# Layer 0 of a two-layer trunk: six buffers for the gMLP's z tiles, its spatial mix moved behind v groups, and the last retention pairs moved between gate units

**Trace summary.** How to read it: one execution, slowest core, us unless ns; L and a number is a source line. 1 busy time by engine, 2 the same in 40 slices (tenths; PEclk the granted TensorE clock), 3 DMA queues, 4 the chain that set the end, 5 groups by cost and what they waited for, 6 DMA issues and landing times.

```text
span 688.3 us, 12477 instructions; the slowest of 8 cores (685.0 to 688.3 us)
## 1 busy us (share of the span) xinstructions
PE 644.3 (94%) x4367; PEld 383.7 (56%) x4367; DVE 366.5 (53%) x816; ACT 300.4 (44%) x515; POOL 44.4 (6%) x87
## 2 busy tenths in 40 slices
PE   0699999879899999999999999999999999999995
PEld 0245645436566655665665656666665656444584
DVE  0273545564384546766998215665557666411234
ACT  0745745437443468777221213111268777510111
POOL 1000000100000000000100000010000000000000
PEclk9889999999999999999999999999999999999998
DMA  8999997742689999697799999899784668550013
GB/s 227 147 167 203 221 202 118 105 94 79 117 138 159 171 165 171 113 158 129 109 159 171 172 169 170 151 168 169 111 149 87 122 93 153 93 92 1 1 47 137
DMA packets 17931, 93.03 MB, mean 135 GB/s; under 512 B 2384, under 2 KB 5840, under 8 KB 8144
## 3 DMA queue, kind: packets, MB, share of 16 engines
q0 software_dynamic: 11088, 78.78, 69.6%
q1 hardware_dynamic: 6784, 13.48, 6.1%
HBM read 165.78 MB, written 5.24 MB: 248 GB/s over the span
## 4 chain that ended last, share of the span: by engine, by line
PE 90%; ACT 3%; DVE 2%; issue 2%; DMA 2%; SPq 0%; DVEq 0%; ACTq 0%
PE ps L678 53%; PE ps L357 17%; PE ps L881 12%; PE ps L414 2%; DMA vecBT<-vecB 2%; PE ps L437 1%; PE ps L375 1%; PE ps L433 1%; ACT sqo L995 1%; PE ps L374 0%; ACT nsq L917 0%; DVE xT L1583 0%; DVE bst L1372 0%; PE ps L551 0%; PE ps L807 0%
## 5 line engine op out<-in xcount | busy, mean ns | idle before, releaser
L678 PE MATMUL ps<-hT,ring 128*128 128x512 bf16 (+1 forms) x1408 | 232.8, 326 | 0.3 <-DVE wbias L1530 0.3
L678 PEld LDWEIGHTS ps<-hT,ring 128*128 128x128 bf16 x1408 | 137.4, 98 | 88.8 <-issue 0.5
L1532 DVE TENSOR_TENSOR tq<-ps,rstd 128x256 f32<-128x256 f32 (+1 forms) x160 | 87.8, 555 | 66.9 <-ACT aT L1166 34.0
L1163 ACT ACTIVATE rl<-tq,wbias 128x256 f32<-128x256 f32 (+1 forms) x128 | 76.3, 606 | 27.1 <-DVE tq L1532 25.9
L881 PE MATMUL ps<-aT,ring 128*128 128x512 bf16 (+1 forms) x512 | 83.8, 326 | 1.1 <-DVE tq L1532 1.1
L678 PE MATMUL ps<-aT,ring 128*128 128x512 bf16 (+1 forms) x512 | 84.2, 326 | 0.0
L1233 DVE SCALAR_TENSOR_TENSOR prod<-ring,scB 128x1024 bf16<-128x1024 bf16 x64 | 76.1, 1218 | 0.0
L881 PEld LDWEIGHTS ps<-aT,ring 128*128 128x128 bf16 x512 | 50.0, 98 | 34.9 <-issue 1.6
L1151 ACT ACTIVATE hT<-xT,Amod 128x256 bf16<-128x256 f32 (+1 forms) x48 | 26.8, 605 | 95.2 <-DVE xT L1495 95.2
L678 PEld LDWEIGHTS ps<-aT,ring 128*128 128x128 bf16 x512 | 49.9, 98 | 32.3
L1166 ACT ACTIVATE aT<-rl 128x768 bf16<-128x768 f32 x64 | 54.0, 843 | 5.9
(11 more groups left out here) (143 smaller groups left out, 660.3 us busy)
## 6 DMA issues: line engine op xcount, KB each, us to landing
ring<-l_ffn_w POOLq DMA_DIRECT2D x32, 1024.0 KB, 15.6
ring<-l_w_mod POOLq DMA_DIRECT2D x24, 1024.0 KB, 16.8
ring<-l_w_in POOLq DMA_DIRECT2D x14, 1024.0 KB, 21.1
xT<-xin SPq DMA_DIRECT2D x4, 768.0 KB, 10.5
xo<-xoth SPq DMA_DIRECT2D x3, 1024.0 KB, 25.1
ring<-l_w_out POOLq DMA_DIRECT2D x4, 768.0 KB, 12.8
ns<-Sfp SPq DMA_DIRECT2D x8, 256.0 KB, 2.3
ring<-l_w_out POOLq DMA_DIRECT2D x2, 1024.0 KB, 14.0
```

What stands on the lines that cost most here:

```text
L678: inst = pe.matmul(PS[b][:, 0:width], w[:, k, m * 128:(m + 1) * 128], rhs(k), start=(first and k == ks[0]), stop=(last and k == ks[-1]))
L1163: act.activation(rl[:, m % 2, a:b_], tq[m % 3][:, a:b_], AF.Relu, bias=wbias[2 * l][:, m, c:c + 1]).then_inc(*ac.up("relu", l, m, gi))
L1532: dve.tensor_tensor(out[:, a:b_], PS[b][:, 0:b_ - a], rstd[:, a:b_], OP.mult).then_inc(*ve.up(*sig, gi))
```

**Old kernel.**

| | before |
|---|---|
| device time, median of three | 690.19 us |
| the profiled execution's own time | 689.33 us |
| its span, slowest core | 688.3 us |
| spans of the 8 cores | 685.0 to 688.3 us |
| TensorE busy | 644.3 us (94%) |
| VectorE busy | 366.5 us (53%) |
| ScalarE busy | 300.4 us (44%) |
| chain that ended last | TensorE 90%, ScalarE 3%, VectorE 2%, issue 2%, DMA 2% |

**Computes.**

```python
def even_mixer(h, s0, w_in, ret_decay_exp, gmlp_ws, gmlp_b, w_out):
    proj = h @ w_in
    q, k, v, g, u, z = jnp.split(proj, ...)
    o, s_fin = bidir_retention(qf, kf, vf, log_gamma, s0)
    o = o * lax.rsqrt(jnp.mean(o * o, axis=-1, keepdims=True) + EPS)
    ret_out = silu(g) * o
    u = jax.nn.gelu(u)
    zf = jax.nn.gelu(z)
    mu = jnp.mean(zf, axis=-1, keepdims=True)
    zf = (zf - mu) * lax.rsqrt(jnp.mean((zf - mu) ** 2, axis=-1, keepdims=True) + EPS)
    sv = jnp.einsum("gpq,bnqgc->bnpgc", gmlp_ws, zc) + gmlp_b
    gm_out = u * sv
    return jnp.concatenate([ret_out, gm_out], axis=-1) @ w_out, s_fin
```

**Change tried.** Gelu and normalised z tiles get six buffers each; the gelus take SBUF space that `onorm` and `sqR` use later. The gelu of a tile runs without a wait for earlier tiles, and its normalisation comes two tiles later in ScalarE's program. Two of the six spatial mixes stay in the z stage, four stand behind v groups 0 to 3. The state sums stand between the statistics of z tiles 0 to 4. The upper halves of v tiles 0 and 1 are copied by ScalarE, not VectorE. Pairs 10 and 11 both stand behind gate unit 0, and the statistics of pair 10 stand inside gate unit 1. The modulations between gate units move from units 1, 3, 4, 5 to units 3, 4, 5, 6, with the ring's order to match.

```diff
-MODS_GATE = {1: (0, 4, 0), 3: (0, 4, 1), 4: (0, 2, 0), 5: (0, 2, 1)}
+MODS_GATE = {3: (0, 4, 0), 4: (0, 4, 1), 5: (0, 2, 0), 6: (0, 2, 1)}
...
-    free += [s[12], ("in0", 0, IN0["g0"])] + s[13:16] + [("in0", 0, IN0["g1"])] + s[16:]
+    free += [("in0", 0, IN0["g0"])] + s[12:16] + [("in0", 0, IN0["g1"])] + s[16:]
...
-    zg = sb("zg", [128, 3, 512])
-    zn = sb("zn", [128, 3, 512], BF16)
+    zn = sb("zn", [128, 6, 512], BF16)
...
+    at_o = pos["at"]
     onorm = sb("onorm", [128, 8, NT], BF16)
+    pos["at"] = at_o
+    zg = sb("zg", [128, 6, 512])
     sqR = sb("sqR", [128, 2, 2, 256], BF16)
...
-            readers[b] = [ac.at("v", t) if hv == 0 else ve.at("v", t)]
+            readers[b] = [ac.at("v", t) if hv == 0 else ac.at("v1", t) if t < 2 else ve.at("v", t)]
...
         for t in range(1, 6):
             z_group(t)
-            if t >= 3:
-                spatial(t - 3)
+            if t >= 4:
+                spatial(t - 4)
...
         v_group(0)
-        spatial(3)
         claim(7)
         for i in range(12):
             if i > 0:
                 v_group(i)
-            if i in (1, 2):
-                spatial(3 + i)
+            if i < 4:
+                spatial(2 + i)
...
-        def g_unit(m):
+        def g_unit(m, between=None):
...
                 readers[b] = [ve.at("gate", m, gi)]
+                if between is not None and gi == 1:
+                    out_stats(between)
...
         out_T(10)
+        out_T(11)
         out_stats(9)
-        g_unit(1)
-        out_T(11)
-        out_stats(10)
+        g_unit(1, between=10)
         out_stats(11)
...
         def z_out(t):
             act.wait_ge(*mm.at("z", t))
+            act.activation(zg[:, t, :], PS[vbank[("z", t)]][:, :], GELU).then_inc(*ac.up("zg", t))
+
+        def z_norm(t):
             if t == 0:
                 act.wait_ge(*mm.at("So", 5, 3))
-            if t >= 3:
-                act.wait_ge(*ac.at("zn", t - 3))
-            act.activation(zg[:, t % 3, :], PS[vbank[("z", t)]][:, :], GELU).then_inc(*ac.up("zg", t))
-
-        def z_norm(t):
-            r = t % 3
             act.wait_ge(*ve.at("z_shift", t))
-            if t >= 3:
-                act.wait_ge(*mm.at("sv", t - 3))
-            act.activation(zn[:, r, :], zg[:, r, :], AF.Identity, scale=bst[:, r, 11:12], bias=bst[:, r, 12:13]).then_inc(*ac.up("zn", t))
+            act.activation(zn[:, t, :], zg[:, t, :], AF.Identity, scale=bst[:, t, 11:12], bias=bst[:, t, 12:13]).then_inc(*ac.up("zn", t))
 
         z_out(0)
         z_out(1)
-        z_norm(0)
         for t in range(2, 6):
             z_out(t)
-            z_norm(t - 1)
+            z_norm(t - 2)
+        z_norm(4)
         z_norm(5)
...
+            if i in (2, 3):
+                t = i - 2
+                act.wait_ge(*mm.at("v", t, 1))
+                act.activation(v_tok[:, t, 512:1024], PS[vbank[("v", i)]][:, :], AF.Copy).then_inc(*ac.up("v1", t))
...
-        for h in range(4):
+        def Sin(h):
             dve.wait_ge(*mm.at("So", 5, h))
             dve.tensor_tensor(Sin4[:, :, h, :], SinF4[:, :, h, :], PS[4 + h][:, :].rearrange("p (d e) -> p d e", d=2), OP.add
                               ).then_inc(*ve.up("Sin", h))
+
         z_stats(0)
+        Sin(0)
         z_stats(1)
         z_shift(0)
+        Sin(1)
         z_stats(2)
         z_shift(1)
+        Sin(2)
         z_stats(3)
         z_shift(2)
-        gm_out(0)
+        Sin(3)
         z_stats(4)
         z_shift(3)
-        gm_out(1)
+        gm_out(0)
         z_stats(5)
         z_shift(4)
-        gm_out(2)
+        gm_out(1)
         z_shift(5)
-        gm_out(3)
...
         for i in range(12):
-            if i % 4 >= 2:
+            if i >= 4 and i % 4 >= 2:
...
-            if i in (1, 2):
-                gm_out(3 + i)
+            if i < 4:
+                gm_out(2 + i)
             mask(i)
...
-        gbank[key] = ((0, 1), (2, 4), (3, 5), (6, 7))[i % 4]
+        gbank[key] = ((0, 1), (2, 4), (5, 3), (6, 7))[i % 4]
```

More of the change, by code:

```diff
@@ L165, in _build @@
     wsT = sb("wsT", [128, 4, 128], BF16)
-    bst = sb("bst", [128, 3, 16])
+    bst = sb("bst", [128, 6, 16])
     mhalf = sb("mhalf", [128, 2])
@@ L336, in pool_program @@
         for t in range(6):
-            r = t % 3
+            r = t
             if t == 0:
@@ L565, in out_T @@
             if h == 2:
-                pe.wait_ge(*ve.at("v", 2 * s + 1))
+                pe.wait_ge(*(ac.at("v1", 1) if s == 0 else ve.at("v", 2 * s + 1)))
             for et in range(2):
@@ L605, in spatial @@
             for g in range(4):
-                inst = pe.matmul(PS[b][:, g * 128:(g + 1) * 128], zn[:, t % 3, g * 128:(g + 1) * 128], wsT[:, g, :], start=True, stop=True)
+                inst = pe.matmul(PS[b][:, g * 128:(g + 1) * 128], zn[:, t, g * 128:(g + 1) * 128], wsT[:, g, :], start=True, stop=True)
             inst.then_inc(*mm.up("sv", t))
@@ L1369, in z_stats @@
         def z_stats(t):
-            r = t % 3
             dve.wait_ge(*ac.at("zg", t))
-            dve.bn_stats(bst[:, r, 0:6], zg[:, r, :]).then_inc(*ve.up("bn", t))
+            dve.bn_stats(bst[:, t, 0:6], zg[:, t, :]).then_inc(*ve.up("bn", t))
             dve.wait_ge(*ve.at("bn", t))
-            dve.bn_aggr(bst[:, r, 8:10], bst[:, r, 0:6]).then_inc(*ve.up("bn2", t))
+            dve.bn_aggr(bst[:, t, 8:10], bst[:, t, 0:6]).then_inc(*ve.up("bn2", t))
             dve.wait_ge(*ve.at("bn2", t))
[L1376 to L1379, removed]
+            dve.tensor_scalar(bst[:, t, 10:11], bst[:, t, 9:10], EPS, None, OP.add).then_inc(*ve.up("z_var", t))
         def z_shift(t):
-            r = t % 3
             dve.wait_ge(*po.at("z_rstd", t))
-            if t >= 3:
-                dve.wait_ge(*ac.at("zn", t - 3))
-            dve.scalar_tensor_tensor(bst[:, r, 12:13], bst[:, r, 8:9], -1.0, bst[:, r, 11:12], OP.mult, OP.mult).then_inc(*ve.up("z_shift", t))
+            dve.scalar_tensor_tensor(bst[:, t, 12:13], bst[:, t, 8:9], -1.0, bst[:, t, 11:12], OP.mult, OP.mult).then_inc(*ve.up("z_shift", t))
         def gm_out(t):
```

**After the run.** New time over old: 0.9916, so faster.

The changed kernel took 684.0 us in the median, the kernel before 689.46 us in the same comparison. The ratio is 0.9916 with a 95% interval of 0.9898 to 0.9934: about 5.8 us less, with 4.6 to 7.0 us inside the interval. The profiled execution took 684.0 us and its span is 683.0 us. Disturbed executions of both kernels (up to 741 us, with a low clock on one die) are left out of the ratio.

The account below looks back on a forecast made before the run. The prediction took TensorE's order to set the end almost everywhere. Gains of 3.4 us in the z and v stage and 2 us in the gate units, about 5.5 us together, gave 684.7 us, range 681.5 to 689.

Parts of the forecast that it names:

- The waits of the spatial mix go (3.4 us), thanks to the buffers: Spatial mix: six buffers and later mixes remove TensorE's five waits for normalised tiles, 3.4 us.
- VectorE's list sets one pause at the second scores, about 3.3 us: Second scores: VectorE's work ahead of its first mask outlasts TensorE's, leaving one pause of about 3.3 us, longer than before.
- the 16 us I had estimated: VectorE ahead of its first mask: sums, statistics and gated outputs some 14 us, plus 2 us of waits and hand-overs.
- its part: TensorE ahead of the second scores: about 13 us for five z groups, two v groups and small work between.
- The low clock stays behind the pause: First v group after the pause: low clock stays, about 1.6 us lost; were it to stay up, gain 5.0 us.
- The z and v stage gives 3.4 us: z and v stage: old waits and hand-overs, less the new pause, with the low clock staying, give back 3.4 us.
- The gate units give about 2 us: Gate units: TensorE's waits behind pair 9 go, about 2 us; the 1.6 us onorm wait ahead of pair 9 stays.
- the three waits (1.1, 0.7 and 0.3 us): Gate units, TensorE's waits after pair 9: 1.1, 0.7 and 0.3 us, said to go with a gate group between.
- Both gains reach the end: Behind the gate units: TensorE is dense and gets no added work, so 3.4 + 2 us reach the end.

**Why the prediction was right, and where it was off.**

The main cause of the 5.8 us: TensorE waited less in two places, and what it waited less for was work on other engines that stood in an unlucky order. From z group 1 to the second scores (those of retention's second pair, whose one PSUM bank comes free with VectorE's first mask) it took 20.18 us before and 16.21 us after. Most of that is ScalarE's order. Before, each normalised tile stood directly behind the next gelu, and ScalarE idled for VectorE's and GpSimd's results ahead of it, so that gelus came about 3.0 us apart. With one tile more between them they come 1.73 us apart, the pace of TensorE's z groups, and VectorE gets through its list sooner. With this order alone put back in the changed kernel the second scores went from 16.21 to 19.07 us on every core, 2.86 us of the 3.97 us, with the six buffers and the late mixes still there. In device time that kernel took 3.9 us less than the kernel before, where the whole change took 5.8 us less, and the two intervals overlap; so the share of the order rests on the trace. The later mixes were in every kernel with the new z stage, and what they bring without the new order on ScalarE, or that order without them, was not measured. The other 2.48 us came from the gate units (30.34 to 27.86 us), where the last two pairs and their statistics now have gate work between them; with that part alone the kernel took about 2.1 us less, with the rest alone 4.1 us less.

Point by point:

- **The waits of the spatial mix go (3.4 us), thanks to the buffers.** They went, but the reason given, "the six buffers and the later mixes", left out the main one, ScalarE's order. With three buffers in the new order the waits stayed away, and the second scores came only 0.55 us later. With ScalarE's old order and six buffers the mixes in the z stage did not wait either, for more z groups stood ahead of them; but TensorE then lost most of that again, at a later mix (1.0 us) and at the second scores (a wait of 4.3 us). There the waits had moved, and most of the time had not been saved; the order on ScalarE saved it.
- **VectorE's list sets one pause at the second scores, about 3.3 us.** Right, and it measured 2.85 us. The list took 15.3 us from its first statistics to the first mask (125.91 to 141.21 us) against the 16 us I had estimated, as VectorE waited only 0.72 us for gelus in it; TensorE needed 13.4 us for its part against 13; and the sum had left out the mask itself and the hand-over behind it, 0.8 us. These errors partly cancel, which is luck. That the pause is this list was shown by putting the masks one gated output earlier: the pause shrank by 1.40 us, the length of one gated output.
- **The low clock stays behind the pause.** Right on the slowest core: a granted clock of 0.52 in the v group behind it, 3.25 us in place of 1.73 us. The price did not change: 3.85 us from the second to the third scores on core 5, the slowest, before and after, 2.17 us on cores where the clock holds. It is not sure to come: 4 of the 8 cores had it before and 5 after.
- **The z and v stage gives 3.4 us.** It gave 3.97 us, less 0.25 us for the last mix, which moved behind the third scores: 3.7 us. The estimate was low by 0.3 us, since the pause was shorter than thought.
- **The gate units give about 2 us.** They gave 2.48 us. The term was made of the three waits (1.1, 0.7 and 0.3 us) and left out a wait of 0.20 us at the output projection, which went too. Against that a new one of 0.16 us came ahead of a gate unit, and some 0.4 us remain, which may be hand-overs; that was not shown.
- **Both gains reach the end.** Right: from the output projection to the end 479.65 us before and 479.67 us after. The sum of 6.2 us shows as 5.3 us in the profiled spans, as core 5 reached z group 1 0.9 us later. Nothing shows that this is the change's doing: in the eight profiles the latest core came to that point at 123.6 to 125.8 us, and within one profile the cores differ by up to 4.1 us.

So the total came out close (684.7 us forecast, 684.0 us measured) with the gain of the z stage and of the gate units each a little larger than forecast, and with the reason for the first only partly named. The change left gain behind: with VectorE's first four masks put ahead of its gated outputs the kernel took 679.05 us, 9.3 us less than the kernel before; with the state sums back ahead of the statistics the second scores came 0.50 us sooner. The two v copies moved to ScalarE were not tried alone. The moved modulations were only tried with the rest of the gate part.

**What to carry to other kernels.**

When a wait of the busiest engine is moved behind more work, look for where it comes back: follow the next wait to the engine that ends it, and count that engine's list from the first input to the item waited for. In an engine that works in order, an item that needs a long round trip through others belongs far enough behind the one that starts the trip; more buffers are then worth little: here the new order ran with three as well as with six, but for 0.55 us. And what others wait for (here the mask of a single bank) goes ahead of what nobody waits for soon: one exchange of two lines on VectorE gave 3.5 us beyond the change.

**What the runs showed of the hardware.**

The low clock behind the pause is not sure to come. A core that had it needed 2.9 to 4.2 us from the second to the third scores, one without it 2.16 to 2.17 us. The end of the low clock can fall behind the third scores; from the second scores to pair 9 a core without it took 31.5 us before and 31.7 to 31.8 us in the kernels with the new z stage, and one with it mostly 1.4 to 2.1 us more (2.8 us on two cores). Counted over the eight cores of each profile:

| idle ahead of the second scores | kernel | cores with the low clock |
|---|---|---|
| 1.45 us | changed, VectorE's first masks ahead of its gated outputs | 0 of 8 |
| 2.17 us | before | 4 of 8 |
| 2.17 us | before, with the change in the gate units | 4 of 8 |
| 2.35 us | changed, state sums ahead of the statistics | 6 of 8 |
| 2.85 us | changed | 5 of 8 |
| 2.85 us | changed, gate units as before | 3 of 8 |
| 3.40 us | changed, three buffers | 8 of 8 |
| 4.29 us | changed, ScalarE's order of before | 8 of 8 |

It came on no core at the shortest idle time and on all 16 at the two longest. Between 2.17 and 2.85 us it came on 22 of 40, and there it doesn't grow with the idle time. The time reported is that of the slowest core, and in each of the seven profiles with a low clock the slowest core was one that had it. That is why removing 1.4 us of idle was worth about 3 us: the 1.7 us of low clock went as well. Eight cores of one profile for each kernel are few, and 5 of 8 and 3 of 8 at the same idle time show how rough the count is. The Trainium skill ("TensorE: Matmul & The Clock Gate", Part 1) says that how many matmuls of the same kernel run at the low clock varies from run to run. Here it varied between the cores of one execution, on the same program: 4 of the 8 cores of the kernel before took 3.2 to 3.9 us between the second and the third scores and 4 took 2.17 us.
